# Two projection units of a mixer layer moved around the GLA gate and the mLSTM output

## The diff under test

In all three lists unit 29 (`Z[29]`) goes ahead of the gate step: on TensorE ahead of `lg`, on ScalarE ahead of `lga`, on VectorE ahead of `lg`. On TensorE unit 30 is cut in two: its first four contraction tiles (`ZA[30]`) stand between `lg` and `mout`, the other four (`ZB[30]`) behind `mout`. `ZA` waits for the evacuation of the unit before, as `Z` does; only `ZB` reports the unit done. No arithmetic changes, and the places of unit 30 in the other two lists stay.

```diff
 ORDER_P
                    ("hn", 0), Z[24], "mbc", Z[25], ("dx", 4), Z[26], "mtok", ZA[27], "nq", ("dx", 5), ZB[27], "mst", Z[28],
-                   "mlog", "lg", Z[29], "mout", Z[30], ("dx", 6), ("hn", 1), "ltok", ("dx", 7), "lst", *OO[0:3], "llog",
+                   "mlog", Z[29], "lg", ZA[30], "mout", ZB[30], ("dx", 6), ("hn", 1), "ltok", ("dx", 7), "lst", *OO[0:3], "llog",
                    OO[3], "lout", OO[4], ("hn", 2), *OO[5:8]] + END
 ORDER_A
-                   Z[24], "mbc", Z[25], ("gate", 1), Z[26], "mtok", "md", Z[27], "mst", Z[28], "mlog", "lga", Z[29], "lgb",
+                   Z[24], "mbc", Z[25], ("gate", 1), Z[26], "mtok", "md", Z[27], "mst", Z[28], "mlog", Z[29], "lga", "lgb",
                    "lk", "mout", Z[30], ("yhi", 0), ("hnb", 1), "ltok", ("yhi", 1), ("yhi", 2), "lst",
 ORDER_V
-                   Z[25], ("md", 1), Z[26], "mtok", ("md", 2), Z[27], "mst", Z[28], "mlog", "lg", Z[29], "lk", ("ld", 0), "mout", Z[30],
+                   Z[25], ("md", 1), Z[26], "mtok", ("md", 2), Z[27], "mst", Z[28], "mlog", Z[29], "lg", "lk", ("ld", 0), "mout", Z[30],
                    ("ld", 1), ("ylo", 0), ("hn", 1), ("ld", 2), "lst", ("ylo", 1), ("ylo", 2), ("lsub", 0), OO[0],
```

## What the kernel has to compute

```python
def _mix(h, st, w_in, ..., gla_w_gate, gla_b_gate, gla_norm, w_out):
    z = jnp.einsum('bld,de->ble', h, w_in)
    (mq, mk, mv, mo, mi, mf, gq, gk, gv, gz, ga, gb, sb, sc, sh, lq, lk, lv, lr, lg) = _split(z, SPLIT_SIZES)
    hm, C1, n1, m1 = _mlstm(heads(mq), heads(mk), heads(mv), ..., C0, n0, m0)
    y_a = sigmoid(mo) * _headnorm(hm, mlstm_norm)
    ...                                               # gated delta net y_b, short convolution y_c
    gate_log = log_sigmoid(lg @ gla_w_gate + gla_b_gate) / 16.0
    hl, Sl1 = _gla(heads(lq), heads(lk), heads(lv), heads(gate_log), Sl0)
    y_d = _headnorm(hl, gla_norm) * silu(lr)
    y = jnp.concatenate([y_a, y_b, y_c, y_d], axis=-1)
    return jnp.einsum('ble,ed->bld', y, w_out), new_states
```

## Where the time went without the edit

| | |
|---|---|
| time, median of 3 runs | 2024.45 us (2023.40 to 2027.79) |
| profiled execution, its own time | 2020.54 us |
| its span | 2018.8 us |
| busy: TensorE / VectorE / ScalarE / GpSimd | 1854.6 / 1181.9 / 835.6 / 186.5 us |
| chain that ended last, by engine | PE 77%, DVE 12%, ACT 4%, issue 3% |
| mean granted TensorE clock | 0.955 of full speed |

### Its profile

How to read it: one execution, slowest core, us unless ns; L and a number is a source line. 1 busy time by engine, 2 the same in 40 slices (tenths; PEclk the granted TensorE clock), 3 DMA queues, 4 the chain that set the end, 5 groups by cost and what they waited for, 6 DMA issues and landing times.

```text
span 2018.8 us, 35347 instructions
## 1 busy us (share of the span) xinstructions
PE 1854.6 (92%) x14277; PEld 1771.9 (88%) x14277; DVE 1181.9 (59%) x1755; ACT 835.6 (41%) x1276; POOL 186.5 (9%) x226
## 2 busy tenths in 40 slices
PE   5999999897999999989999999969999999999983
PEld 5988987797999999979988878859999999999973
DVE  4765454655333333366745347558788788788773
ACT  5532233434222223256222345236556556556552
POOL 2022200101000000010321001000000000000021
PEclk9999998898999999989999979979999999999995
DMA  5211021122942233222111211238678678678673
GB/s 162 88 43 43 22 83 50 49 66 78 417 177 91 84 95 104 86 69 76 43 32 41 67 57 48 67 128 268 216 252 270 218 249 270 216 247 274 215 224 89
DMA packets 74993, 271.20 MB, mean 134 GB/s; under 512 B 13728, under 2 KB 16176, under 8 KB 72832
## 3 DMA queue, kind: packets, MB, share of 16 engines
q1 hardware_dynamic: 63328, 219.77, 34.2%
q0 software_dynamic: 11552, 49.81, 7.4%
HBM read 234.22 MB, written 35.32 MB: 134 GB/s over the span
## 4 chain that ended last, share of the span: by engine, by line
PE 77%; DVE 12%; ACT 4%; issue 3%; DMA 2%; POOL 1%; SPq 0%; DVEq 0%; POOLq 0%; ACTq 0%
PE ps L648 76%; DVE sb_w_lo L2340 4%; DVE sb_s L1696 2%; DVE sb_afg L2376 1%; ACT sb_s L1215 1%; ACT sb_w_hi L1206 1%; DVE sb_s L1704 1%; DMA sb_w_raw<-in_wd 1%; PE ps L1145 1%; POOL sb_y L506 1%; DVE sb_h_lo L1696 0%; DVE sb_gb L1696 0%; ACT sb_ga L1215 0%; PE ps L1135 0%; ACT L1210 0%
## 5 line engine op out<-in xcount | busy, mean ns | idle before, releaser
L648 PE MATMUL ps<-sb_h_hi,sb_w_hi 128*128 128x260 f32 x1904 | 559.3, 294 | 25.1 <-DVE sb_h_lo L1696 19.9
L648 PE MATMUL ps<-sb_h_hi,sb_w_lo 128*128 128x260 f32 x1904 | 547.5, 288 | 0.0
L648 PE MATMUL ps<-sb_h_lo,sb_w_hi 128*128 128x260 f32 x1904 | 546.9, 287 | 0.0
L648 PEld LDWEIGHTS ps<-sb_h_hi,sb_w_hi 128*128 128x128 f32 x1904 | 369.5, 194 | 37.0 <-issue 21.7
L648 PE MATMUL ps<-sb_hg,sb_w_hi 128*128 128x320 f32 x1408 | 378.7, 353 | 15.1 <-DVE sb_w_lo L2340 8.3
L1629 ACT ACTIVATE sb_w_hi<-sb_w_raw 128x1024 fp32r<-128x1024 f32 (+1 forms) x241 | 276.2, 1146 | 250.2 <-PE ps L648 236.8
L1206 ACT ACTIVATE sb_w_hi<-sb_w_raw 128x1024 fp32r<-128x1024 f32 (+2 forms) x141 | 150.8, 1070 | 544.5 <-PE ps L648 544.3
L648 PEld LDWEIGHTS ps<-sb_h_lo,sb_w_hi 128*128 128x128 f32 x1904 | 369.3, 194 | 2.1 <-issue 1.9
L648 PEld LDWEIGHTS ps<-sb_h_hi,sb_w_lo 128*128 128x128 f32 x1904 | 368.7, 194 | 0.0
L1693 DVE TENSOR_TENSOR sb_w_lo<-sb_w_raw,sb_w_hi 128x1024 fp32r<-128x1024 f32 (+2 forms) x141 | 178.0, 1263 | 309.3 <-ACT sb_w_hi L1206 309.1
L648 PE MATMUL ps<-sb_hg,sb_w_lo 128*128 128x160 f32 x1408 | 331.9, 236 | 0.0
(11 more groups left out here) (279 smaller groups left out, 2365.9 us busy)
## 6 DMA issues: line engine op xcount, KB each, us to landing
sb_w_raw<-in_wgu SPq DMA_DIRECT2D x223, 512.0 KB, 4.0
sb_w_raw<-in_wd SPq DMA_DIRECT2D x80, 704.0 KB, 6.6
sb_w_raw<-in_wz SPq DMA_DIRECT2D x62, 512.0 KB, 3.6
rows_y<-sb_s POOLq DMA_DIRECT2D x16, 1280.0 KB, 33.2
sb_w_raw<-in_wo SPq DMA_DIRECT2D x16, 384.0 KB, 3.1
rows_y<-sb_x POOLq DMA_DIRECT2D x16, 320.0 KB, 5.6
sb_x<-in_xT SPq DMA_DIRECT2D x8, 260.0 KB, 5.2
rows_h<-sb_rows POOLq DMA_DIRECT2D x5, 416.0 KB, 5.0
```

The source lines that it names most:

```text
L648: return pe.matmul(out, lhsT, rhs, start=start, stop=stop, skip_group_check=True)
```

## Measured

The edit hardly moved the run time (-0.28%).

The kernel takes 2019.38 us (median) with the change and 2025.26 us without it on the same chip: a ratio of 0.9972, 95% interval 0.9960 to 0.9984, or 5.7 us (3.2 to 8.1) less. Timed once more on one chip with two of the experiments the ratio was 0.9979 (0.9970 to 0.9989).

A forecast was written before the change was run, and what follows sets the result against it. The stretch was taken as bound first by TensorE, then VectorE. TensorE saves about 4.8 us a layer (2.8 plus 1.9), of which 2.4 reach VectorE's run; over two layers 4.8 us, giving 2019.6 us, range 2015.5 to 2023.0.

The forecast's parts named there:

- TensorE's gain per layer: TensorE from mlog to unit 30's end: 2.8 us of gap plus 1.9 us on lg saved, about 4.8 a layer.
- The clock: Unit 29, directly behind mlog at 354.66: if its clock rises as before, it ends near 362.8 and lg runs at full clock.
- The rival: Unit 29 and lg stay at half clock: VectorE's split near 388.9, each layer loses 1.9 us, about 2028; no separate chance.
- What of it reaches the end: VectorE's split of unit 30: at 384.7 instead of 387.06 behind the gate's chain, so 2.4 us earlier in each layer.
- why unit 30 is cut: TensorE behind lg: ZA, mout and ZB follow without a wait, unit 30 ending near 381.3 instead of 386.2.

## Afterwards

### Why the prediction was right, and what it missed

**Main cause.** The change makes one stage of each layer shorter, the one from the mLSTM's scores to GLA's decode step: from 44.13 to 41.45 us in the first layer and from 43.71 to 41.34 in the second, 5.05 us together. TensorE no longer idles 2.82 us ahead of the GLA gate's projection and runs it at the full clock, so the last projection unit of the stage (unit 30) ends 4.9 us sooner in the first layer and 4.5 in the second, and about half of that reaches the end. The kernel became 5.7 us faster (3.2 to 8.1), where 4.8 were forecast. That its time, 2019.38 us, lies 0.2 us from the 2019.6 forecast is luck: the interval is 5 us wide, and the sum started from 2024.45 us for the kernel before, which took 2025.26 beside the changed one.

**TensorE's gain per layer: right.** The prediction took 2.8 us for the gap ahead of the gate's projection and 1.9 us for the projection at full clock, so that unit 30 ends near 381.3 in the first layer. The gap is gone, the projection took 2.02 us instead of 3.83, and unit 30's last matmul began at 380.84 and took 0.28 us.

**The clock: the condition held.** It was assumed that unit 29's clock rises as it did behind the projection. During the scores ahead of it TensorE was busy 8.02 of 8.10 us at a granted clock of 0.50; unit 29 then ran 4.6 us at 0.51 and the rest at 1.00 (0.50 is 1.2 GHz, 1.00 is 2.4 GHz). Before, behind the projection, unit 29 had 5.2 us at 0.50. The rival, in which unit 29 and the projection stay at half the clock and the kernel takes about 2028 us, did not come about.

**What of it reaches the end: right, within 0.3 us a layer.** The prediction let 2.4 of TensorE's 4.8 us through in each layer, since the chain of the GLA gate over ScalarE and VectorE starts later and then sets when VectorE splits the next weights, which had waited for unit 30. What passed was 2.68 and 2.37 us. The gate's last multiplication (`lk`) was forecast at 377.3 and stood at 377.11, the split at 384.7 and stood at 384.28. That this chain took over was shown from both sides: three idle passes of VectorE in it (2.2 us) made the stage 2.35 and 2.15 us longer after the change, and the kernel then took 0.9995 (0.9986 to 1.0004) of the time before; in the kernel before they changed the stage by -0.15 and 0.12 us, as they went into a wait of 3.56 us.

**Missed: why unit 30 is cut.** The prediction only said that its first half, the mLSTM's output and its second half follow without a wait, and gave no price for the other way. That they do is a condition of the gain. With unit 30 whole behind the mLSTM's output, and all else as changed, TensorE waited about 1.5 us for ScalarE to read the projection and then ran at a granted clock of 0.50 for over 2 us. In the first layer unit 30 ended some 3 us later than with the halves, and the kernel took 1.0005 (0.9996 to 1.0014) and, on another occasion, 0.9997 (0.9988 to 1.0006) of the time before: no gain clear of the noise, with a stage that was still 3.34 and 2.76 us shorter. Cut alone, with unit 29 in its old place, it gave 1.0008 (0.9998 to 1.0017). In these runs the two parts pay only together.

**Missed: the stretches outside the stage.** The sum took them as unchanged. There TensorE's clock stepped at other points of the work from kernel to kernel, and in part from trace to trace. With unit 30 whole, a sum of squares in four matmuls took 2.12 us at a clock of 0.50 instead of 1.16 us at 1.00, and fourteen matmuls of the router's preparation 3.67 us instead of 1.99. With the start of the dense part these stretches took back about 3 us of the 3.34 and 2.76 saved; that this is where the gain went is argued, from two traces against one of the kernel before, and not shown. In the changed kernel as it is they were worth between 1.1 us more gain and 0.15 us less, so the forecast was not upset by them; that they could be left out was luck. The Trainium skill ("TensorE: Matmul & The Clock Gate", What's actually happening) says that the clock gate's window runs freely and does not start anew with a kernel. The traces agree as far as they go: in code ahead of the change, 189 to 191 us into the span, TensorE was busy throughout at a granted clock of 0.50 in one trace of the changed kernel and of 1.00 in another, and the code up to the change took 1.23 us less than in the kernel before's trace in the one and 0.35 us less in the other. What fixes the step at the sum of squares, which fell one way in both traces of the changed kernel and the other way in both with unit 30 whole, stays open.

### What to carry to other kernels

When work is moved on the engine that sets a stage, look at the waits of the other engines behind it: their sum (here 3.56 and 1.77 us on VectorE) is how far the other chain may move before it takes over, and only a part of the saving reaches the end. Here, in the first layer and counted from the scores, the gate's chain came 2.8 us later and unit 30 ended 4.9 us sooner, 7.7 us against 5.3 of waits, so 2.4 of the 4.9 us were lost and 2.5 should pass (2.68 did). A piece of dense work put into a wait can be worth more than the wait that it fills: half of unit 30 filled a wait of 1.5 us, the clock did not fall there, and unit 30 ended some 3 us sooner. For changes of some 0.2%, set the same instructions of two traces against each other before a difference in the total is laid to the stage that was changed, and take a second trace of each.

### What was not expected of the hardware

- A wait of about 1.5 us behind the 2.0 us of the gate's projection (eight matmuls from 32 rows) went with a fall of TensorE's clock in both traces with unit 30 whole; in the first, 2.30 us at 0.50 followed. A wait of 3.1 us ahead of the four matmuls of the sum of squares left it at 1.00 in one kernel and at 0.50 in another.
- Such a step cost 0.96 us on four matmuls and 1.68 us on fourteen. It came in the one trace with one pass of 0.73 us in the gate's chain, 470 us earlier (the four matmuls took 2.11 us instead of 1.16), and not in the one with three passes (1.16 us). What sets it off, these runs do not show.
